# Attention jobs of four lanes, half-row scores and one compressed product for a two-layer transformer

## What was changed

The selected and windowed jobs of a head pair become one job of four lanes, and the two latent jobs of a tile too: ten jobs a layer and twelve steps. The transposes follow the scores by one step, the values by two. Scores are taken from 64 rows, one group from each row half, in turn. The compressed probabilities of all eight heads are transposed at once, and their values are spread over 8 x 16 rows by one more product and one VectorE multiply, so that one 128-row product per group adds the branch. A step's late gate products stand together ahead of the values. The split of the keys is dropped. The experts' loop of the first pass is written out, and the last expert no longer gathers for a next one.

```diff
-JOBS = ([("mla", i, hp) for i in range(NT) for hp in range(2)]
-        + [(kind, i, r) for i in range(NT) for r in range(4) for kind in ("sel", "win")])
-FIRST_SPARSE = {i: JOBS.index(("sel", i, 0)) for i in range(NT)}
-LAG_TURN, LAG_PV = 2, 3
+JOBS = [("mla", i, 0) for i in range(NT)] + [("nsa", i, r) for i in range(NT) for r in range(4)]
+FIRST_SPARSE = {i: JOBS.index(("nsa", i, 0)) for i in range(NT)}
+LANES = 4
+LAG_TURN, LAG_PV = 1, 2
 STEPS = len(JOBS) + LAG_PV
 
 LATE_UNITS = [(c, t) for c in (8, 9, 10) for t in range(NT)]
-LATE_STEPS = STEPS - 2
+LATE_STEPS = STEPS - 1
...
+        probs = [heads[:, 0:1024], xT[:, 0:4, :].rearrange("p a b -> p (a b)"), tmp[:, 0:1024]]
+        vexp = tmp[:, 1024:1536].rearrange("p (g r d) -> p g r d", g=2, r=4)
+        head_rows = setup_rows[0:N_CMP, 4, :]
+        pcT = xT[:, 12, :].rearrange("p (t q) -> p t q", t=NT)
...
+            for it in range(N_EXPERTS):
+                expert(it // PAIR, it % PAIR, last=(it == N_EXPERTS - 1))
...
-                link(V.tensor_copy(xT[64:P, 10:12, :], xT[64:P, 8:10, :]))
-                V.memset(xT[64:P, 8:10, :], 0.0)
-                V.memset(xT[0:64, 10:12, :], 0.0).then_inc(keys_split, 1)
...
+                halves = [(L, "s", j, half) for half in range(2)]
+                for half, key in enumerate(halves):
+                    add = causal[:, k0:SEQ] if kind == "mla" else bias[:, 4 * half + r, k0:SEQ]
+                    bank_written(dve, key)
+                    V.scalar_tensor_tensor(out=v[:, 2 * nk * half:2 * nk * half + 2 * nk].rearrange("p (a k) -> p a k", a=2),
+                                           in0=ps[:, bank(key), 0:2 * nk].rearrange("p (a k) -> p a k", a=2),
+                                           scalar=(MQ if kind == "mla" else HD) ** -0.5,
+                                           in1=add.unsqueeze(1).to_broadcast([P, 2, nk]),
+                                           op0=ALU.mult, op1=ALU.add).then_inc(bank_free[bank(key)], 1)
+                for key in halves:
+                    bank_read(dve, key)
+                V.tensor_reduce(nmax[:, b, :], v.rearrange("p (a k) -> p a k", a=LANES), AX.X, ALU.max,
+                                negate=True).then_inc(max_ready, 1)
...
+                key = (L, "pc", i)
+                bank_written(dve, key)
+                V.tensor_copy(pcT[:, i, :], ps[:, bank(key), 0:P]).then_inc(bank_free[bank(key)], 1)
+
+            def values_spread(L):
+
+                key = (L, "vrep")
+                bank_written(dve, key)
+                V.tensor_tensor(vexp, ps[:, bank(key), 0:P].rearrange("p (g d) -> p g d", g=2).unsqueeze(2).to_broadcast([P, 2, 4, HD]),
+                                bc(row_head[:, :].rearrange("p (g r) -> p g r", g=2), HD), ALU.mult).then_inc(vexp_ready, 1)
+                dve.wait_ge(vexp_ready, L + 1)
+                dve.sem_inc(bank_free[bank(key)], 1)
...
             def job_scores(L, j):
                 kind, i, r = JOBS[j]
                 nk = P * (i + 1)
...
+                halves = [(L, "s", j, half) for half in range(2)]
+                for key in halves:
+                    bank_taken_over(pe, key)
+                for a_ in range(2):
+                    for half, key in enumerate(halves):
+                        o = ps[:, bank(key), a_ * nk:a_ * nk + nk]
+                        if kind == "mla":
+                            h = 2 * half + a_
+                            ins = mm(o, mT[0:MQ, h, P * i:P * i + P], mT[0:MQ, 4 + h, 0:nk], start=True, stop=True)
+                        else:
+                            g = slice(64 * half, 64 * half + 64)
+                            ins = mm(o, xT[g, 4 + r, P * i:P * i + P], xT[g, 8 + a_, 0:nk], start=True, stop=True)
+                        if a_ == 1:
+                            done(ins, key)
 
             def job_turn(L, j):
                 kind, i, r = JOBS[j]
...
                 n = len(JOBS) * L + j
...
                 pe.wait_ge(probs_ready, n + 1)
...
+                w = 2 * (i + 1)
+                for half in range(2):
+                    key = (L, "p", j, half)
+                    bank_taken_over(pe, key)
+                    for c in range(w):
+                        o = P * (w * half + c)
+                        ins = turn(ps[:, bank(key), P * c:P * c + P], probs[n % 3][:, o:o + P], ident[:, :])
+                    done(ins, key)
 
             def compressed_turn(L, i):
                 pe.wait_ge(cmp_p, NT * L + i + 1)
...
+                key = (L, "pc", i)
+                bank_taken_over(pe, key)
+                done(turn(ps[:, bank(key), 0:P], pcs[:, i, :, :].rearrange("p h n -> p (h n)"), ident[:, :]), key)
 
             def job_value(L, j):
 
                 kind, i, r = JOBS[j]
                 n = len(JOBS) * L + j
...
+                key = (L, "mlao" if kind == "mla" else "nsao", i, r)
+                bank_taken_over(pe, key)
+                for half in range(2):
+                    bank_read(pe, (L, "p", j, half))
+                if kind == "nsa" and r == 0:
+                    bank_read(pe, (L, "pc", i))
+                    pe.wait_ge(vexp_ready, L + 1)
+                nk = P * (i + 1)
+                if kind == "mla":
+                    for pair in range(2):
+                        for kc in range(i + 1):
+                            for h in range(2):
+                                p_ = probsT[:, n % 2, nk * (2 * pair + h) + P * kc:nk * (2 * pair + h) + P * kc + P]
+                                ins = mm(ps[64 * h:64 * h + 64, bank(key), P * pair:P * pair + P], mv[:, kc, 2 * pair + h, :], p_,
+                                         start=(kc == 0), stop=(kc == i))
+                else:
+                    for a_, v0 in enumerate((VS, VW)):
+                        for kc in range(i + 1):
+                            for g in range(2):
+                                o = nk * (2 * g + a_) + P * kc
+                                mm(ps[64 * g:64 * g + 64, bank(key), 0:P], proj[:, kc, v0 + HD * g:v0 + HD * g + HD],
+                                   probsT[:, n % 2, o:o + P], start=(a_ == 0 and kc == 0), stop=False)
+                    for g in range(2):
+                        ins = mm(ps[64 * g:64 * g + 64, bank(key), 0:P], vexp[:, g, r, :], pcT[:, i, :], start=False, stop=True)
                 ins.then_inc(pv_done, 1)
...
+                key = (L, "vrep")
+                bank_taken_over(pe, key)
+                done(mm(ps[:, bank(key), 0:P], head_rows,
+                        ckv_c[0:N_CMP, 2:4, :], start=True, stop=True), key)
...
-                pe.wait_ge(keys_split, L + 1)
...
-                    for unit, k in late[:1]:
+                    for unit, k in late:
                         project(L, *unit, (k,))
                     if 0 <= s - LAG_PV < len(JOBS):
                         job_value(L, s - LAG_PV)
-                    for unit, k in late[1:]:
-                        project(L, *unit, (k,))
...
+            def expert(pair, o, last=False):
                 it = pair * PAIR + o
                 ffn(EXPERT_CHUNKS, it * EXPERT_HALVES + DENSE_HALVES, it * EXPERT_UNITS + NT * len(DENSE_GROUPS),
                     (0,), [512] * EXPERT_UNITS, lambda k, t: e_hi[:, k, :], lambda k, t: e_lo[:, k, :],
                     lambda t: 2, lambda t: 3, lambda t: 0, lambda t: 4,
-                    before_last=lambda: gather(it + 1, 0), before_last_down=lambda: gather(it + 1, 1),
+                    before_last=None if last else lambda: gather(it + 1, 0),
+                    before_last_down=None if last else lambda: gather(it + 1, 1),
...
-            with pe.Fori(0, PAIRS) as pair:
-                for o in range(PAIR):
-                    expert(pair, o)
+            for it in range(N_EXPERTS):
+                expert(it // PAIR, it % PAIR, last=(it == N_EXPERTS - 1))
             crowded = pe.value_load(flag_i[0:1, 0:1], min_val=0, max_val=1)
```

More of the change, by code:

```diff
@@ L77, in bank_uses @@
         use("turn", [(L, "xt", t, b) for t in range(NT) for b in range(4)])
-        use("turn", [(L, "mt", t, b) for t in range(NT) for b in range(2)] + [(L, "kct")])
+        use("turn", [(L, "mt", t, b) for t in range(NT) for b in range(2)] + [(L, "kct"), (L, "vrep")])
         for j, (kind, i, r) in enumerate(JOBS):
             if j == FIRST_SPARSE[i]:
-                use("turn", [(L, "pc", i, h) for h in range(2)])
-            use("turn", [(L, "p", j)])
+                use("turn", [(L, "pc", i)])
+            use("turn", [(L, "p", j, half) for half in range(2)])
         use("turn", [(L, "merge", t, h) for t in range(NT) for h in range(2)])
@@ L90, in bank_uses @@
         use("score", [(L, "z", h) for h in range(4)] + [(L, "S", h) for h in range(4)])
-        use("score", [(L, "sc", i) for i in range(NT)] + [(L, "s", j) for j in range(len(JOBS))])
+        use("score", [(L, "sc", i) for i in range(NT)] + [(L, "s", j, half) for j in range(len(JOBS)) for half in range(2)])
```

(127 more changed lines are left out.)

41 lines of the change are left out of this document (13 added, 28 removed).

## The computation

```python
def reference(x, ...):
    for layer in range(DEPTH):
        h = rmsnorm(x, mix_norm[layer])
        proj = h @ w_in[layer]
        y_sb = stick_breaking_attention(...) @ sb_w_o[layer]
        y_nsa = native_sparse_attention(...) @ nsa_w_o[layer]
        y_mla = multi_head_latent_attention(...) @ mla_w_o[layer]
        g = jax.nn.sigmoid((gate_logits + b_gate[layer]).astype(jnp.float32)).astype(x.dtype)
        merged = g[:, :, 0] * y_sb + g[:, :, 1] * y_nsa + g[:, :, 2] * y_mla
        x = x + merged @ w_out[layer]
        ...
# in native_sparse_attention, per query block: compressed, selected and windowed keys
    o = gb[..., 0:1] * o_c + gb[..., 1:2] * o_s + gb[..., 2:3] * o_w
```

## The kernel as it stood

| | before |
|---|---|
| time, median of 3 (us) | 1856.86 |
| profiled execution (us) / its span | 1857.58 / 1855.8 |
| mean granted TensorE clock | 0.983 |
| busy PE / DVE / ACT (us) | 1768.5 / 1304.0 / 1016.6 |
| attention steps, first layer, 165 to 245 us: busy PE / DVE / ACT | 79.26 / 41.19 / 31.16 |
| attention steps, second layer, 655 to 735 us: busy PE / DVE / ACT | 79.26 / 40.38 / 30.82 |
| DVE copy and two clears of the key rows, first layer | 123.45 to 125.19 us |

### One profiled run, no edit

How to read it: one execution, slowest core, us unless ns; L and a number is a source line. 1 busy time by engine, 2 the same in 40 slices (tenths; PEclk the granted TensorE clock), 3 DMA queues, 4 the chain that set the end, 5 groups by cost and what they waited for, 6 DMA issues and landing times.

```text
span 1855.8 us, 20653 instructions
## 1 busy us (share of the span) xinstructions
PE 1768.5 (95%) x7980; PEld 1354.9 (73%) x7980; DVE 1304.0 (70%) x1240; ACT 1016.6 (55%) x943; POOL 37.8 (2%) x68
## 2 busy tenths in 40 slices
PE   7989998999899799989999999999999999999997
PEld 5855546888777555578878878788788788787786
DVE  4545546444456454568888888888888888888886
ACT  3414333443334243447767677677677676677674
POOL 1100000000001000000000000000000000000000
PEclk9989999999999899989999999999999999999999
DMA  8425216554343352469989989999899899899890
GB/s 276 164 91 182 91 46 227 185 180 153 141 147 129 119 161 81 147 243 359 370 306 360 371 301 358 339 338 363 307 358 365 305 365 366 306 360 356 315 364 25
DMA packets 202601, 464.69 MB, mean 250 GB/s; under 512 B 6766, under 2 KB 20692, under 8 KB 202505
## 3 DMA queue, kind: packets, MB, share of 16 engines
q1 hardware_dynamic: 201348, 461.71, 69.2%
q10 hardware_dynamic: 1156, 1.61, 0.2%
HBM read 462.24 MB, written 1.06 MB: 250 GB/s over the span
## 4 chain that ended last, share of the span: by engine, by line
PE 84%; DVE 7%; issue 3%; ACT 3%; DMA 1%; POOL 1%; DVEq 0%; ACTq 0%; SPq 0%
PE ps L1876 55%; PE ps L1519 7%; PE ps L1547 5%; PE ps L1807 3%; PE ps L1554 2%; ACT w_hi L855 2%; PE ps L1980 2%; PE ps L1889 1%; PE ps L1680 1%; PE ps L1637 1%; PE ps L1949 1%; PE ps L1648 1%; PE ps L1683 1%; DVE hT L1318 1%; DVE w_lo L1336 1%
## 5 line engine op out<-in xcount | busy, mean ns | idle before, releaser
L1336 DVE TENSOR_TENSOR w_lo<-arena,w_hi 128x2048 fp32r<-128x2048 f32 (+1 forms) x345 | 782.5, 2272 | 199.1 <-ACT w_hi L855 198.3
L855 ACT CAST w_hi<-arena 128x2048 fp32r<-128x2048 f32 (+1 forms) x345 | 653.9, 1896 | 257.1 <-PE ps L1876 257.1
L1876 PE MATMUL ps<-w_hi,e_hi 128*128 128x512 f32 x896 | 358.6, 400 | 2.1 <-DVE e_lo L1414 1.4
L1876 PE MATMUL ps<-w_hi,e_lo 128*128 128x512 f32 x896 | 351.0, 392 | 0.0
L1876 PE MATMUL ps<-w_lo,e_hi 128*128 128x512 f32 x896 | 241.4, 391 | 0.0
L1876 PEld LDWEIGHTS ps<-w_hi,e_hi 128*128 128x128 f32 x896 | 168.4, 188 | 40.5 <-issue 4.2
L1876 PEld LDWEIGHTS ps<-w_lo,e_hi 128*128 128x128 f32 x896 | 168.2, 188 | 37.3
L1876 PEld LDWEIGHTS ps<-w_hi,e_lo 128*128 128x128 f32 x896 | 168.4, 188 | 36.2 <-issue 1.0
L1876 PE MATMUL ps<-w_hi,a_hi 128*128 128x512 f32 x536 | 168.3, 395 | 3.2 <-DVE a_lo L1310 3.2
L1876 PE MATMUL ps<-w_hi,a_lo 128*128 128x512 f32 x536 | 166.7, 392 | 0.0
L1876 PE MATMUL ps<-w_lo,a_hi 128*128 128x512 f32 x536 | 142.8, 391 | 0.0
(11 more groups left out here) (298 smaller groups left out, 1968.3 us busy)
## 6 DMA issues: line engine op xcount, KB each, us to landing
arena<-in_moe_w_gate_dram SPq DMA_DIRECT2D x56, 2048.0 KB, 10.2
arena<-in_moe_w_up_dram SPq DMA_DIRECT2D x56, 2048.0 KB, 10.1
arena<-in_moe_w_down_dram SPq DMA_DIRECT2D x56, 2048.0 KB, 9.5
arena<-in_w_in_dram SPq DMA_DIRECT2D x20, 2048.0 KB, 9.5
arena<-in_dense_w_gate_dram SPq DMA_DIRECT2D x5, 2048.0 KB, 8.3
arena<-in_dense_w_up_dram SPq DMA_DIRECT2D x5, 2048.0 KB, 7.9
arena<-in_dense_w_down_dram SPq DMA_DIRECT2D x5, 2048.0 KB, 7.9
arena<-in_nsa_cmp_w_dram SPq DMA_DIRECT2D x4, 2048.0 KB, 8.2
```

The source lines that it names most:

```text
L855: nc.scalar.copy(w_hi[q % SPLIT_BUFS][:, 0:w], src[:, w * half:w * half + w]).then_inc(hi_ready, 1)
L1336: V.tensor_tensor(w_lo[q % SPLIT_BUFS][:, 0:w], src[:, w * half:w * half + w], w_hi[q % SPLIT_BUFS][:, 0:w].bitcast(F32), ALU.subtract).th ...
L1876: ins = mm(out_, lhs, rhs, start=(opening and k == 0 and n == 0), stop=(closing and k == rows - 1 and n == len(which) - 1))
```

## Measured

New time over old: 0.9776, so faster.

| | before | after |
|---|---|---|
| time, median of 4 each (us) | 1856.29 | 1814.95 (1813.63 to 1816.47) |
| profiled execution (us) / its span | 1857.58 / 1855.8 | 1816.47 / 1814.8 |
| attention steps, first layer, first scores to first output product | 162.42 to 252.76: 90.34 us | 162.77 to 236.47: 73.70 us |
| attention steps, second layer | 651.71 to 742.05: 90.34 us | 630.41 to 704.11: 73.70 us |
| everything else in the span | 1675.1 us | 1667.4 us |

The ratio of after to before is 0.9776, with a 95% interval of 0.9759 to 0.9793: 41 us faster.

A forecast was written before the change was run, and what follows sets the result against it. TensorE was taken to set the attention stage's time, busy 79.3 of 80 us. Savings on values, scores, transposes, changes of kind and copies, less 1 us, made 17.5 us a layer, 35 in all: 1821 us, 8 in 10 between 1811 and 1836.

The forecast's parts named there:

- Values: Attention value products: selected, windowed and compressed halves all side by side; second tile saves 5 us a layer, first 4, latent 0.4.
- Scores: Attention scores from half-row products side by side: second tile's jobs 1.74 to 1.08 us, first's 0.87 to 0.64; 3.5 a layer.
- Fewer changes of kind: Attention steps: eleven fewer steps change between product kinds, about 0.2 us each, saving 2 us a layer.
- Compressed transposes and their wait: Attention stage: 16 compressed transposes become two and a wait for VectorE's copy shrinks, saving 2 us a layer.
- new waits: Attention stage: the spread product, the wait for larger last copies and a coarser start cost 1 us a layer back.
- The copy and clears on VectorE: Before the stick scores: the 1.7 us copy and clears leave the chain TensorE awaits, saving 1.5 us a layer.
- The unrolled experts: Expert stage: unrolling and dropping the last gather give about nothing, as that gather runs in a wait for the last remainders.
- The strongest rival: Ten attention steps each wait 2 us or more, straight-line experts lose 3 us each; ends near 1865; slower: 0.03.
- A step of the second tile: Attention steps: a step takes some 7 us of TensorE on the second tile.
- VectorE's scaling: Second-tile attention step: VectorE's new scores, maximum and scaling end near 5.2 us, ahead of the transposes.

## Afterwards

### Why the prediction was right in its mechanism, and which terms were off

The forecast was 1821 us, between 1811 and 1836; 1814.95 was measured. It argued that TensorE alone sets the time of the attention steps, so that work taken from it there comes off the end. That held. Of 35 us forecast 32 were in the steps and 3 outside; 33.3 came in the steps and 7.7 outside, so that the whole fell further than forecast for reasons that the forecast didn't have.

- **Main cause.** The two groups' products run side by side in halves of the array, in the value products above all. The steps fell from 90.34 to 73.70 us in each layer, 33.3 of the 41 us. With full-row scores, values taken group after group with a 15-row compressed product (which leaves out the compressed branch of every head but the first), and split late products, but still ten jobs of four lanes, the steps were 86.5 us and the kernel took 1845.66 us: 12.8 of the 16.6 us a layer were gone. Of these, 10.3 came back with the value products alone (steps 84.0 us), an estimated 7.0 as lost overlap and 3.4 as changes to and from the 15-row shape. Fewer and larger jobs alone are not the cause; they and the single compressed transpose account for the other 3.8 us.
- **Values, 9.4 us a layer forecast, 9.3 measured** (19.13 to 9.87). The order is needed: group after group with 128-row products cost 3.8 us a layer (steps 77.5 us). In that order 15 rows in the closing product cost another 6.5 (84.0 us); what they would cost behind products in turn was not run. The Trainium skill, TensorEngine Tiling (Array Packing), Key Properties, states that changing the tiling mode drains TensorE, and that different tiles can execute matmuls in parallel. The trace agrees with both: with 15-row products between the groups, eight value instructions took 1.02 us and the groups did not overlap; with 128-row ones in turn, sixteen took 0.92 us.
- **Scores, 3.5 us a layer forecast: the term that was mis-sized.** The products themselves fell by 3.6 us, as forecast. But with full-row scores put back, and nothing else, the steps grew by only 2.1 us. Half-row scores make their neighbours dearer: the transposes ahead by 0.73 us a layer and the gate products behind by 0.81. The forecast had put the cost of changing shape into one general term for fewer steps, and counted none for the new shape: it booked 3.5 us where 2.1 came.
- **Fewer changes of kind, 2 us a layer forecast.** The gate products with their bias fell by 1.9 us, but the transposes rose by 1.2, so net 0.7. That includes the 1.5 us that the half-row scores put on these two; with full-row scores the net fall was 2.3 us, so the term itself was about right. Standing in one group is worth 0.5 of it: with the group split again the steps were 74.2 us.
- **Compressed transposes and their wait, 2 us, against 1 us of new waits.** Transposes fell by 1.7 us and all waits by 1.2, so together 3.0 where 1 was forecast. The larger copies cost one wait of 0.87 us at the end, where the kernel before waited 0.82 and 0.73; in between they hide behind the gate products. This error and the one on the scores cancelled: 16 us a layer were forecast for the steps, 16.6 came.
- **The copy and clears on VectorE, 1.5 us a layer forecast: not seen at the end.** In the first layer the second pair of stick scores starts 2.4 us earlier (123.42 against 125.80), but the attention steps 0.35 us later (162.77 against 162.42). Two things took the lead back: a wait of 0.61 us for VectorE just ahead of the steps, and the clock under the stick sums (the products with a triangle of ones that follow the stick scores), which start at 147.50 and took 5.27 us where the kernel before took 3.64. The granted clock was 1.00 in a stretch of them before and 0.57 in the same stretch after. These are that stretch of before, the same one of after, which lies 2 us earlier, and all of the sums with values taken group after group and 15 rows, a kernel that is the changed one up to the steps (columns: window, length, busy time of PE, PEld, DVE, ACT, POOL, granted clock, DMA share, GB/s):

```profile
149.00:153.00 4.00, 3.55 (x24) 3.35 (x25) 2.44 (x6) 0.65 (x1) 0.00 (x0) 1.00 1.05 399
```

```profile
147.00:151.00 4.00, 3.50 (x13) 3.14 (x14) 1.38 (x4) 0.70 (x1) 0.00 (x0) 0.57 1.05 398
```

```profile
146.15:149.79 3.64, 3.64 (x24) 3.43 (x25) 1.99 (x5) 0.20 (x1) 0.00 (x0) 1.00 1.05 397
```

  TensorE did 13 instructions in the stretch where it had done 24. In the third kernel the clock stayed up, and the steps began at 159.79, 2.6 us earlier than before. So what the dropped copy and clears bring in the first layer depends on where the low clock falls. Between the second output product of one layer and the first scores of the next the changed kernel gained 5.0 us (398.9 to 393.9), and with copy and clears put back that stretch was 396.0. But kernels without them, and with the same code there, took 393.9 to 397.3 us, so no run shows a share of it to be theirs.
- **The unrolled experts, nothing forecast.** The last gather did run in a wait, as forecast: without it TensorE waits 2.15 us there for VectorE. But the three returns of the loop had cost TensorE 0.7 to 1.1 us each (3.78 to 4.20 us from spread products to the next expert, against 3.10), and each expert's wait was 0.93 to 1.02 us and is now 0.83. From the first expert's spread products to the last one's, with the clock at 1.00 in both, the time fell from 900.5 to 897.0 us, and the end after it is 1.1 us longer. With loops put back it was 903.7 us.
- **The strongest rival did not come.** It had the four-lane chain too slow for a step, and straight-line experts losing 3 us each to fetching their code. A step of the second tile took 6.87 us (220.91 to 227.78), about the 7 forecast; VectorE's scaling ended 5.4 us after its start, near the 5.2 forecast, and 0.54 us ahead of the transposes. The experts got faster.
- **Outside the steps, 7.7 us gained (1675.1 to 1667.4).** About 3.5 us are the loops. An estimated 4.3 are the clock: its mean was 0.983 before and 0.985 after, and the share missing, times the span, is 31.5 and 27.2 us. Kernels with the same code outside the steps bear such a pricing out: 1665.9 us at a mean clock of 0.986, 1667.4 at 0.985, 1674.2 at 0.982, 1674.5 at 0.981. So do executions of one kernel: with the late products split they took 1818.81, 1821.48 and 1824.58 us at 0.984, 0.982 and 0.981. So no run shows some 4 of the 41 us to be the change's own work. Why the clock was lower in some kernels and executions stays open.

### What to carry to other kernels

Where a matmul uses half the array's rows or columns, place its partner in the other half and write the two in turn; products in long runs by half overlap only at the border. Keep every product of such a group in one shape: each change to or from a 15-row product cost an estimated 0.14 us, and none of the products overlapped across it. Price a new shape with what it costs its neighbours, here 0.2 us a job, before the saving is booked. When a saving of a few us is to be judged by the whole time, compare the mean granted clocks first: 0.005 of it is some 9 us of these 1820.

### What the runs showed of the hardware

- Overlap between halves reaches only a few instructions: ten and ten in sequence took 1.95 us, ten and ten in turn 1.24, while four and four in sequence had taken 0.60 in the kernel before, about as good as in turn.
- Going from full-row products to half-row ones and back cost about 0.2 us a job, seen in the products before and behind: 1.5 us over eight jobs.
- The same code can meet either level of the clock. The stick sums took 5.27 us at a granted clock of 0.68 in the changed kernel, with a stretch at 0.57 of TensorE's 2.4 GHz, so mostly at its lower level of 1.2 GHz, and 3.64 us at 1.00 in one that has the same code up to there. In both the kernel before and the changed one the clock was near 0.50 for some us from 125 on, behind a wait for VectorE of 5 to 7 us, and back at full level in between. Whether the shorter wait brought the second drop isn't shown.
- Steps whose code is unchanged repeated to 0.1 us between kernels and layers, while the stages with waits near them moved by several.
